# Hybrid decoder block: the final norm and the input projection's steps placed elsewhere in the order

### What does this kernel compute?

```python
# per sequence: x (8192, 1024) float32
h = rms_norm(x, norm1_g) * (1 + sc1) + sh1
q, k, v, gb, gc, xs = split(h @ w_in + b_in)          # 512, 128, 128, 512, 512, 512
y_attn = sliding_window_attention(rope(q), rope(k), v, sinks)     # window 128
y_conv = gc * causal_dwconv3(gb * xs, conv_w)
y = concat(rms_norm(y_attn, ga), rms_norm(y_conv, gc_))
x = x + g1 * (y @ w_o)
h = rms_norm(x, norm2_g) * (1 + sc2) + sh2
gate, val = split(h @ w_up)                            # 2816 each
f = silu(causal_dwconv3(gate, ffn_conv_w, ffn_conv_b)) * val
x = x + g2 * (f @ w_down)
return rms_norm(x, final_norm_g)
```

### What does the change do?

In the cost list the 17 wide input projection steps get weight 2.4 and the six last steps 1.2, where all had 2.2, and the group that holds them ends at 0.655 of a chunk where it ended at 0.63. The eight steps of the final norm of chunk c-1, which stood behind the odd "dn" steps 15 to 29 of chunk c, stand behind its even "up" steps 4 to 18.

```diff
     for t in range(23):
-        yield ("win", t), 2.2
+        yield ("win", t), 2.4 if t < 17 else 1.2
@@
 def ffn_rounds(c):
     for t in range(NJ + 2):
         yield ("up", t), 4.3
+        if c > 0 and t % 2 == 0 and 4 <= t < 20:
+            yield ("fin", (t - 4) // 2), 0.0
     for u in range(8 * NB + 2):
         yield ("dn", u), 1.05
-        if c > 0 and u % 2 == 1 and 15 <= u < 31:
-            yield ("fin", (u - 15) // 2), 0.0
@@
-SPANS = [(("tab", "n1", "t1", "win"), 0.02, 0.63), (("att", "wo", "t2"), 0.66, 0.955)]
+SPANS = [(("tab", "n1", "t1", "win"), 0.02, 0.655), (("att", "wo", "t2"), 0.66, 0.955)]
```

### What did one profiled run look like?

The page is one execution under the profiler, slowest core; times in us unless marked ns, Lnnn a source line. Parts: engine busy times, 40 slices in busy tenths (PEclk is TensorE's granted clock), DMA queues, the critical chain, the costliest instruction groups (busy, mean ns, idle before and its releaser), DMA issues.

```text
span 2866.9 us, 49268 instructions; the slowest of 8 cores (2857.5 to 2866.9 us)
## 1 busy us (share of the span) xinstructions
PE 2702.5 (94%) x14400; PEld 1266.0 (44%) x14400; DVE 1807.8 (63%) x3876; ACT 1361.9 (48%) x2290; POOL 418.4 (15%) x756
## 2 busy tenths in 40 slices
PE   2569999999999999999999999999999999999997
PEld 1234444444444444444444444444444444444443
DVE  2656857666575666757666675766667576665653
ACT  4465354545545354454535445453544545354442
POOL 0121510202011020201102020110302012030202
PEclk9779999999999999999999999999999999999999
DMA  9989875765647565564756557475665647565454
GB/s 289 319 280 322 271 201 159 192 177 149 201 138 216 155 186 180 145 211 133 223 155 184 179 146 209 135 223 156 181 180 145 210 137 221 155 184 173 134 155 140
DMA packets 320772, 540.82 MB, mean 189 GB/s; under 512 B 145216, under 2 KB 154432, under 8 KB 320512
## 3 DMA queue, kind: packets, MB, share of 16 engines
q1 hardware_dynamic: 296192, 450.90, 54.9%
q0 software_dynamic: 24320, 86.78, 8.4%
HBM read 443.45 MB, written 55.57 MB: 174 GB/s over the span
## 4 chain that ended last, share of the span: by engine, by line
PE 84%; DMA 5%; DVE 4%; issue 3%; ACT 3%; SPq 1%; POOL 0%; DVEq 0%; ACTq 0%; POOLq 0%
PE ps L698 20%; PE ps L662 19%; PE ps L678 19%; PE ps L571 14%; PE ps L644 7%; DMA sb_fT<-ada_w_l 2%; PE ps L604 1%; ACT sb_a1b L840 1%; DVE sb_a1b L1073 1%; PE ps L619 1%; DMA sb_wdn<-wdn_bf 1%; ACT sb_a1b L846 1%; DVE sb_yTc L971 1%; DMA sb_wdn<-ada_w_l 1%; PE ps L581 0%
## 5 line engine op out<-in xcount | busy, mean ns | idle before, releaser
L662 PE MATMUL ps<-sb_hTf,sb_wsu 128*128 128x512 bf16 x2816 | 664.2, 380 | 25.9 <-DVE sb_a1b L1073 21.3
L698 PE MATMUL ps<-sb_wdn,sb_fT 128*128 128x512 bf16 x2816 | 664.6, 380 | 3.6 <-DMA sb_wdn<-wdn_bf 3.3
L678 PE MATMUL ps<-sb_hTf,sb_wsu 128*128 128x512 bf16 x2816 | 662.6, 379 | 0.0
L1063 DVE SCALAR_TENSOR_TENSOR sb_a1b<-ps,sb_pack,sb_a1b 128x511 f32<-128x511 f32 x352 | 263.6, 749 | 477.8 <-ACT sb_a1b L840 477.4
L571 PE MATMUL ps<-sb_hTm,sb_wsi 128*128 128x512 bf16 x2176 | 499.8, 380 | 6.2 <-ACT sb_wsi L742 4.7
L662 PEld LDWEIGHTS ps<-sb_hTf,sb_wsu 128*128 128x128 bf16 x2816 | 273.5, 98 | 355.4 <-issue 34.4
L678 PEld LDWEIGHTS ps<-sb_hTf,sb_wsu 128*128 128x128 bf16 x2816 | 275.5, 98 | 332.3
L698 PEld LDWEIGHTS ps<-sb_wdn,sb_fT 128*128 128x128 bf16 x2816 | 261.4, 98 | 318.6 <-issue 36.0
L840 ACT ACTIVATE sb_a1b<-ps,sb_pack 128x512 f32<-128x512 f32 x352 | 270.4, 768 | 211.0 <-PE ps L662 189.5
L723 ACT ACTIVATE sb_junk<-sb_xin 128x1024 bf16<-128x1024 f32 x192 | 202.4, 1054 | 296.3 <-DVE sb_xin L1047 255.1
L571 PEld LDWEIGHTS ps<-sb_hTm,sb_wsi 128*128 128x128 bf16 x2176 | 212.8, 98 | 265.4 <-issue 11.5
(11 more groups left out here) (133 smaller groups left out, 2477.7 us busy)
## 6 DMA issues: line engine op xcount, KB each, us to landing
sb_wsu<-wup_bf SPq DMA_DIRECT2D x660, 256.0 KB, 3.3
sb_wdn<-wdn_bf SPq DMA_DIRECT2D x150, 512.0 KB, 4.1
sb_wsi<-ws_bf SPq DMA_DIRECT2D x135, 512.0 KB, 3.6
out<-sb_xin POOLq DMA_DIRECT2D x64, 512.0 KB, 4.7
sb_xin<-x POOLq DMA_DIRECT2D x52, 512.0 KB, 7.9
sb_xin<-w_up_l SPq DMA_DIRECT2D x24, 512.0 KB, 10.3
wup_bf<-sb_wsu POOLq DMA_DIRECT2D x44, 256.0 KB, 7.3
sb_xin<-w_down_l SPq DMA_DIRECT2D x22, 512.0 KB, 6.8
```

Source lines behind the costliest of these rows:

```text
L662: ins = e.matmul(ps[t % 2][:, :], lhsT=wsu[n % NWU][:, 0, kc, :], rhs=hTf[:, kc, :], start=kc == 0, stop=kc == 7)
L678: ins = e.matmul(ps[2 + j % 2][:, :], lhsT=wsu[n % NWU][:, 1, kc, :], rhs=hTf[:, kc, :], start=kc == 0, stop=kc == 7)
L698: ins = e.matmul(ps[tt][:, :], lhsT=fT[:, j, tt * 128:(tt + 1) * 128], rhs=wdn[w % NWD][:, j - DB[b][0], :], start=j == 0, stop=j == NJ - 1)
L1063: e.scalar_tensor_tensor(out=a[:, 1:T], in0=gate[:, 0:T - 1], scalar=fw[:, j, 1:2], in1=a[:, 1:T], op0=ALU.mult, op1=ALU.add).then_inc(dv_ ...
```

### How long did it take before?

| | value |
|---|---|
| median of the timed runs | 2868.94 us |
| profiled execution, its own time | 2868.72 us |
| span of its slowest core | 2866.9 us (cores 2857.5 to 2866.9) |
| TensorE busy, matmuls | 2702.5 us, 94% |
| VectorE busy | 1807.8 us, 63% |
| ScalarE busy | 1361.9 us, 48% |
| GpSimd busy | 418.4 us, 15% |
| TensorE's share of the chain of waits | 84% |
| final norm's multiply on VectorE (L1104) | x64, median 1277 ns |

### What did the forecast say?

TensorE was taken to bound the kernel, so only its gaps matter. A gap longer by 1.8 us and a new wait of 1.3 us gave 3.1 us for each of 15 chunks, 46 us, to 2914 us; predicted 2912, range 2852 to 2945.

### What happened to the run time?

New time over old: 1.0196, so slower.

The changed kernel is slower: ratio 1.0196 to the kernel before, 95% interval 1.0183 to 1.0209. On 2868.9 us that is 2925 us, 56 us more. The median of all its runs is 2931.3 us; it lies above that because it holds runs in which one die ran at a lower clock, and the ratio leaves those out.

The account below looks back on a forecast made before the run.

Parts of the forecast that it names:

- gaps of TensorE: Whole kernel: TensorE is busy 94% of the span, so only its gaps matter; the repeating one is about 1.4 us per chunk.
- The burst: End of the input projection: evictions moved two steps later last 9.1 us against 5.9 us of TensorE work; gap 3.2 us.
- A new wait of 1.3 us at the start of the projection: First projection product of each overlapped chunk: waits 1.3 us because the last four affines end 2.4 us later.
- The final norm's multiplies: VectorE's queue: four output multiplies of 1.28 us did not hold TensorE up there, so removing them pays nothing.
- The other side: End of the projection: value products cover the burst, 21.3 us of gate waits go without a new one; 2848 us.
- the first term: End of the input projection: TensorE's gap becomes 3.2 us instead of 1.4, plus 1.8 us a chunk.

### Why was the prediction right, and where it was not?

The kernel became slower by a ratio of 1.0196 (1.0183 to 1.0209), about 2925 us. The forecast was 2912 us (its sum gave 2914), slower, in a range of 2852 to 2945. The main cause is the new spacing of the input projection: it puts the last channel and V evictions two steps later, where TensorE has too little work left beside them, so that it stands idle for 3.2 us a chunk (0.38 us in front of the last V tiles and 2.80 us in front of the attention scores; 1.4 us before, in front of a gate product), and its clock then falls to half for the first down products. With the new spacing alone, and the final norm left where it was, the ratio is 1.0199 (1.0170 to 1.0228).

- **What bounds the kernel: gaps of TensorE.** Right. The busy times of VectorE and ScalarE moved by less than 1%, and what was found of the loss is waits and a slower clock of TensorE.
- **The burst keeps its length and loses its cover, so the gap grows from 1.4 to 3.2 us.** Right. The forecast put the last V eviction 9.1 us behind the start of the value product; it came 9.0 us behind. The chunk read after the change has 0.38 and 2.80 us of idle. Over the span 52.4 us of waits stand where 21.3 stood, 31 us more, against a forecast of 27; the first overlapped chunk has more than its share (waits of 4.14 and 3.56 us). With VectorE's V evictions alone set ahead of the last taps, the wait for V fell from 42.8 to 2.2 us and the ratio to 1.0064 (1.0044 to 1.0085).
- **A new wait of 1.3 us at the start of the projection, because the last affines end 2.4 us later: 1.38 us for an eviction and a SiLU, 1.05 us for a Square.** Wrong. The step that failed: "and behind a Square of the final norm (1.05)". The Square stands behind the affines, not ahead of them. The 1.38 us were no addition either: an eviction and a SiLU stood among the affines before, and the eight affines take 6.93 us from the first start to the last end before and after. And the slack of 1.14 us was read from one chunk; over 14 chunks it was 1.02 to 2.80 us. After the change it is 0.2 us, with the product straight behind the value product. Such a wait occurs once in the span (1.3 us), not 15 times. 20 us of the forecast were not there.
- **The clock.** Missing from the sum, and as large as the gap's growth. Behind the idle stretch of the chunk read the granted clock is 0.57 over 4 us, and eight down matmuls take 3.59 us instead of 1.90. Filling the stretch with 24 unread matmuls a chunk left the wait's end where it was, kept the clock at 1.00, and brought the ratio to 1.0098 (1.0081 to 1.0115): 28 us for the clock. The Trainium skill, page "TensorE: Matmul & The Clock Gate", section "Part 1: The HAM clock gate (the "warmup" mystery)", tells of a gate that passes half or all of the clock depending on how busy the array has been. The trace agrees: the clock was 0.57 behind 4 us with 1.42 us of work, and 1.00 where the stretch was filled. In 3 of 112 chunk ends (14 on each of eight cores, the first left out) the clock stayed at 1.00 behind the same waits. The 1.4 us gap of the kernel before did not trigger it in the steady chunks.
- **The final norm's multiplies pay nothing by leaving the down product.** Right: moving the final norm alone gives 1.0009 (0.9997 to 1.0022), and gate waits for the taps of 24.8 us against 21.3.
- **The other side, 2848 us, if the gate waits for the taps vanish without a new one.** They did vanish (0.2 us are left), but the new wait stood one step further on.

So two errors of opposite sign met: 20 us too many for a wait that did not come, 25 to 28 too few for the clock. The direction and the first term rest on the right reading; that the total came within 13 us is luck.

Accounting: 31 us of longer waits and 25 to 28 us for the clock make 56 to 59 us, against 56 measured (52 to 60). A single chunk says the same. From its scores to those of the next it takes 167.6 us before (1167.92 to 1335.48), 171.0 us after the change (1186.23 to 1357.22) and 169.4 us with the stretch filled (1183.73 to 1353.11): 1.8 us for the longer gap and 1.6 us for the clock. What keeps the kernel with early V evictions 18 us above the kernel before was read from its waits (about 0.6 us at the taps and 0.6 us behind the f tile in each chunk) and not taken apart further. Which of the two edits of the spacing does it, the weights or the group's end, stays open.

### What carries over to other kernels?

When a burst of evictions is moved in an order that all engines share, lay its length beside the work that the bound engine still has before it needs the last result; only what that work covers is free. Here a 9.0 us burst stood beside 5.9 us of work. Price a longer idle stretch of TensorE with what follows it: 3.2 us of idle cost 1.7 us more behind it, while the kernel that had it broken into waits of about 0.6 us kept its clock. And for each instruction that is counted into a queue, write the order out to the place where it stands, since one that falls a step later costs nothing there, and take a slack from several chunks, not from one.

### What did the runs show of the hardware?

The idle stretch was not empty: sixteen matmuls with one column each (0.54 us) and two V tiles (1.05 us for 16 matmuls) lie between the waits of 0.38 and 2.80 us, and the clock fell all the same. It fell at 109 of 112 chunk ends (14 on each of eight cores, the first left out); on cores 2, 4 and 6 it stayed at 1.00 at the chunk end near 500 us, behind the same waits. What made these three differ stays open. With the stretch filled by 2.78 us of 256-column matmuls it fell at none of them, and with the wait broken into pieces of 0.17 to 0.63 us neither. In their full-clock stretches all eight cores ran 128x512 matmuls at 1.73 us for eight starts, 216 ns each.
